# Sliding-window attention: the value products of four query tiles in one block, with eight buffers of transposed probabilities

**Profile.** The page is one execution under the profiler, slowest core; times in us unless marked ns, Lnnn a source line. Parts: engine busy times, 40 slices in busy tenths (PEclk is TensorE's granted clock), DMA queues, the critical chain, the costliest instruction groups (busy, mean ns, idle before and its releaser), DMA issues.

```text
span 2564.3 us, 47672 instructions
## 1 busy us (share of the span) xinstructions
PE 2521.9 (98%) x19265; PEld 2486.0 (97%) x19265; DVE 1779.8 (69%) x2316; ACT 1129.6 (44%) x1667; POOL 250.5 (10%) x377
## 2 busy tenths in 40 slices
PE   8999999999999999999999999999999999999998
PEld 7889999999999999999999999999999999999998
DVE  8887444445444888888888887888888888887522
ACT  5566444445322555555555555333333333335321
POOL 2121221122000001000000001100000000000000
PEclk9999999999999999999999999999999999999999
DMA  6321222222322345555555557986456646323331
GB/s 209 108 58 56 93 86 93 84 87 88 133 83 83 110 161 213 196 183 184 189 196 196 184 181 256 341 271 222 145 169 228 204 123 218 101 64 95 114 107 44
DMA packets 222315, 381.66 MB, mean 149 GB/s; under 512 B 17696, under 2 KB 153504, under 8 KB 220192
## 3 DMA queue, kind: packets, MB, share of 16 engines
q1 hardware_dynamic: 181936, 211.40, 26.4%
q0 software_dynamic: 38992, 166.42, 17.5%
q10 hardware_dynamic: 1184, 0.92, 0.1%
HBM read 293.01 MB, written 85.66 MB: 148 GB/s over the span
## 4 chain that ended last, share of the span: by engine, by line
PE 58%; DMA 1%; DVE 1%; SPq 1%; issue 0%; ACT 0%; POOL 0%; ACTq 0%; DVEq 0%
PE tile L726 34%; PE misc L726 15%; PE tile L633 8%; PE misc L633 1%; DMA raw<-in_w 1%; SPq L599 1%; DMA dop<-hid_operands 0%; PE misc L818 0%; DVE o_lo L2119 0%; PE misc L861 0%; DVE acc L1758 0%; ACT o_hi L1141 0%; DVE acc L1756 0%; DVE dop L2202 0%; DVE raw L2145 0%
## 5 line engine op out<-in xcount | busy, mean ns | idle before, releaser
L1141 ACT ACTIVATE o_hi<-raw 128x1024 fp32r<-128x1024 f32 x427 | 452.0, 1060 | 685.8 <-PE tile L726 230.5
L2119 DVE TENSOR_TENSOR o_lo<-raw,o_hi 128x1024 fp32r<-128x1024 f32 x427 | 522.2, 1223 | 177.0 <-ACT o_hi L1141 175.8
L633 PE MATMUL tile<-x_hi,w_hi 128*128 128x288 f32 (+1 forms) x2144 | 485.1, 304 | 0.9 <-DVE acc L1865 0.4
L633 PE MATMUL tile<-x_hi,w_lo 128*128 128x288 f32 (+1 forms) x2144 | 468.0, 296 | 0.0
L633 PE MATMUL tile<-x_lo,w_hi 128*128 128x288 f32 (+1 forms) x2144 | 467.0, 296 | 0.0
L726 PE MATMUL misc<-dop,o_hi 128*128 128x288 f32 x2048 | 412.9, 296 | 3.4 <-DVE acc L2177 2.7
L726 PE MATMUL tile<-t_r,o_hi 128*128 128x288 f32 x1856 | 370.3, 295 | 1.4 <-ACT c_two L1141 0.8
L633 PEld LDWEIGHTS tile<-x_hi,w_hi 128*128 128x128 f32 (+1 forms) x2144 | 341.9, 188 | 9.7 <-issue 5.9
L633 PEld LDWEIGHTS tile<-x_lo,w_hi 128*128 128x128 f32 (+1 forms) x2144 | 345.8, 188 | 1.3
L633 PEld LDWEIGHTS tile<-x_hi,w_lo 128*128 128x128 f32 (+1 forms) x2144 | 345.5, 187 | 1.3
L726 PEld LDWEIGHTS misc<-dop,o_hi 128*128 128x128 f32 x2048 | 328.2, 188 | 5.0 <-issue 4.1
(11 more groups left out here) (309 smaller groups left out, 3651.8 us busy)
## 6 DMA issues: line engine op xcount, KB each, us to landing
w_raw<-in_w SPq DMA_DIRECT2D x150, 512.0 KB, 3.6
raw<-in_w SPq DMA_DIRECT2D x512, 128.0 KB, 2.8
dop<-hid_operands POOLq DMA_DIRECT2D x56, 1152.0 KB, 8.6
raw<-in_w SPq DMA_DIRECT2D x116, 512.0 KB, 4.5
hid_operands<-x_hi POOLq DMA_DIRECT2D x29, 1008.0 KB, 5.0
hid_operands<-x_lo POOLq DMA_DIRECT2D x29, 1008.0 KB, 6.8
h_rows<-acc POOLq DMA_DIRECT2D x8, 1152.0 KB, 4.9
acc<-h_rows POOLq DMA_DIRECT2D x6, 1152.0 KB, 8.1
```

Source lines behind the costliest of these rows:

```text
L633: ins = nc.tensor.matmul(dst[:, h, :], w, x[:, h * HALF:(h + 1) * HALF], start=first and a == 0, stop=last and a == 2)
L1141: return nc.scalar.activation(out, in_, func, scale=scale)
L2119: V.tensor_tensor(o_lo[g % 3][:, :], raw[n % 2][SOURCE[s]][:, :], o_hi[g % 3][:, :], ALU.subtract)\
```

**Timings so far.**

| | before |
|---|---|
| time, median of 3 runs | 2564.83 us (2564.14 to 2566.44) |
| profiled execution, own time | 2565.85 us |
| its span | 2564.3 us |
| TensorE busy | 2521.9 us (98%) |
| VectorE busy | 1779.8 us (69%) |
| ScalarE busy | 1129.6 us (44%) |
| TensorE busy in 185 to 225 us, two sliding pairs | 39.01 of 40.00 us |
| VectorE busy in the same stretch | 31.67 of 40.00 us |

**Computes.**

```python
def sink_attention(q, k, v, mask, sinks):
    s = jnp.einsum("bnqhgd,bnkhd->bnhgqk", q, k, preferred_element_type=jnp.float32) * ATTN_SCALE
    if mask is not None:
        s = jnp.where(mask[:, :, None, None], s, -jnp.inf)
    sink = sinks.astype(jnp.float32).reshape(1, 1, N_KV_A, Q_PER_KV, 1, 1)
    m = jnp.maximum(jnp.max(s, axis=-1, keepdims=True), sink)
    e = jnp.exp(s - m)
    p = e / (jnp.sum(e, axis=-1, keepdims=True) + jnp.exp(sink - m))
    return jnp.einsum("bnhgqk,bnkhd->bnqhgd", p.astype(v.dtype), v)
```

**Modification.** For the sliding pairs the value products of query tiles 0 and 1 leave slot 7 and join those of tiles 2 and 3 in slot 11. The transposed probabilities `s_pt` get eight buffers in place of four, so that all eight steps are held until slot 11, and the copies of steps 4 to 7 no longer wait for value products of the same pair. The eight buffers take the spare memory under the weight ring, where the probabilities `s_p` were, and `s_p` takes the place of `s_pt`. The FoX pairs keep their slots and four buffers.

```diff
-VALUES_AT = {7: (0, 1), 11: (2, 3), 13: (4,)}
+VALUES_AT = {"swa": {11: (0, 1, 2, 3), 13: (4,)}, "fox": {7: (0, 1), 11: (2, 3), 13: (4,)}}
+BUFFERS = {"swa": 8, "fox": 4}
...
         w_lo = sb("w_lo", [128, RING, 1024], f32r, ring)
         spare = ExitStack()
-        s_p = sb("s_p", [128, 4, 2 * 128 + 1], f32, spare)
+        s_pt = sb("s_pt", [128, 8, 256], f32, spare)
         spare.close()
         f_pt = sb("f_pt", [128, 4, 512], f32, spare)
...
         sv = sb("sv", [128, 6, 128], f32, swa)
-        s_pt = sb("s_pt", [128, 4, 256], f32, swa)
+        s_p = sb("s_p", [128, 4, 2 * 128 + 1], f32, swa)
         cos_t = sb("cos_t", [128, TOK], f32, swa)
...
-                for qt in VALUES_AT.get(j, ()):
+                for qt in VALUES_AT[kind].get(j, ()):
                     s = min(2 * qt + 1, STEPS - 1)
                     pe.wait_ge(turn_out, lin(g0 + s + 2, i, dg))
...
-                            probs = pt[0:keys, (2 * qt + head) % 4, 128 * k:128 * k + 128] if qt < 4 else \
+                            probs = pt[0:keys, (2 * qt + head) % BUFFERS[kind], 128 * k:128 * k + 128] if qt < 4 else \
                                 f_pt5[0:keys, half] if k == 4 else pt[0:keys, 0, 128 * k:128 * k + 128][:, half]
...
                     act.wait_ge(turned, lin(g0 + s + 3, i, dg))
-                    act.wait_ge(weighed, lin(g0 + (2 if s < 4 else 6 if s < 8 else 10), i, dg))
+                    act.wait_ge(weighed, lin(g0 + (2 if s < BUFFERS[kind] else 6 if s < 8 else 10), i, dg))
                     width = turn_width(kind, qt)
-                    ins = copy(pt[:, s % 4, 0:width], turn_ps[:, 0:width])
+                    ins = copy(pt[:, s % BUFFERS[kind], 0:width], turn_ps[:, 0:width])
```

**Estimate beforehand.** The prediction took VectorE to pace seven of eight sliding pairs: 7 x 0.69 = 4.8 us more, less some 0.4 us in the last pair and half a microsecond between pairs, about +4.0 us: 2568.8 us, 8 in 10 between 2563.5 and 2571.5.

**After the run.** About level: a run takes 0.17% more time than it did.

| | before | after |
|---|---|---|
| median, 22 runs each | 2565.82 us | 2569.41 us |
| ratio | | 1.0017 (95%: 1.0011 to 1.0023) |
| span of the profiled execution | 2564.3 us | 2568.1 us |
| first score of the first sliding pair to the first value transposes behind the last | 188.55 us | 191.56 us |

The medians differ by 3.6 us of 2566, 0.14%; the ratio is 1.0017, and its interval leaves out 1. The last line of the table is read from TensorE's timeline (96.97 to 285.52 us before, 97.44 to 289.00 us after): 3.0 of the 3.8 us by which the two spans differ arise there.

A forecast was written before the change was run, and what follows sets the result against it.

The forecast's parts named there:

- VectorE paces the middle of a pair: Sliding pairs: after the first few steps VectorE and ScalarE set the pace; VectorE's row maximum waits for TensorE 24 of 72 times.
- the block is free ahead of the wait and paid behind it: Middle sliding pair: 0.80 us saved ahead of TensorE's wait only lengthens its idle; the records added behind it cost time.
- The price of the longer block: Merged value block on TensorE, behind the wait for VectorE: twelve more records cost about 0.69 us in each of seven pairs.
- The freed time: TensorE, middle pair: the 0.80 us saved ahead of the wait should only make the idle 0.50 us longer.
- the delay that vanishes between pairs: Waits between sliding pairs: another half a microsecond of the added time may vanish there.
- The last pair: Last sliding pair, VectorE less busy: ScalarE's copy waits 1.31 us for the value block; merging may gain some 0.4 us.
- Faster by way of one entry and exit less: Sliding pairs, if TensorE sets the pace: saves some 0.3 us a pair, about 2562 us; chance of faster 0.11.

**Why the prediction was right.**

The main cause: in the sliding pairs the early value block had stood in time in which TensorE would else have waited for VectorE, and the change moved it behind the last such wait, where its matmuls cost 0.65 us a pair. Slots are the places, counted from 0, between the projection's products at which a pair's attention work is put; in a middle pair TensorE's last wait for VectorE stands ahead of slot 10, the early block stood in slot 7, and the merged block stands in slot 11. The two traces put 3.0 us on the sliding pairs (188.55 us before, 191.56 us after), and the medians differ by 3.6 us (ratio 1.0017, 1.0011 to 1.0023), against a forecast of +4.0 us and 2568.8 us; 2569.41 us was measured.

The total alone says little, for the stated range, 2563.5 to 2571.5 us, holds the time of before as well. Part of the closeness is luck: for the sliding pairs the sum was 1.0 us too high, and some of that was made up outside of them, where the spans of the two profiled executions differ by another 0.8 us, 0.47 us of it ahead of the first pair, with no cause shown.

Point by point:

- That VectorE paces the middle of a pair was right. Its row maxima lie 1.81, 1.70 and 1.82 us apart in a middle pair before and after. With VectorE relieved of most of the query turning, a middle pair of the kernel before went from 20.40 to 19.70 us, and merging the blocks made it shorter, 19.69 to 19.34 us, in place of longer, 20.40 to 21.05 us.
- That the block is free ahead of the wait and paid behind it was right in size too. A middle pair takes 20.4 us with the early block in slot 7 (eight buffers alone, 20.39 to 20.46 us), 20.7 us with it in slot 9, where 0.66 us of a wait is left for it, 21.4 us in slot 10, behind the last wait, where all of its 0.98 to 1.00 us is paid, and 21.05 us merged into slot 11, which saves one entry and one exit.
- The price of the longer block, forecast at 0.69 us from twelve records at the distance that twelve and sixteen records gave, was 0.65 us.
- The freed time, I wrote, would lengthen the wait of 0.50 us ahead of slot 10. It did not: that wait kept its 0.50 us, and new waits of 0.20 and 0.36 us appeared ahead of slots 8 and 9, nearer to where the block had been. For the sum this is the same.
- The term that was mis-sized is the delay that vanishes between pairs: half a microsecond was forecast, about 1.2 us was measured. Seven pairs have the longer block behind their last wait, as forecast, but what pairs 0 and 1 lose is taken up in pairs 1 and 2, so that only five of the distances grow. VectorE is still busy with the forget gates at the start of pairs 1 and 2, and TensorE's waits there shrank from 0.76 to 0.31 us and from 0.82 to 0.29 us. Seven times 0.65 us, less 1.2 us and less the 0.36 us of the last pair, gives the 3.0 us measured. The wait of 0.88 us at the start of the last pair absorbed nothing: it was 0.88 us again, because it follows VectorE's work on the queries, which had moved along.
- The last pair, where VectorE has no queries to turn, gained 0.36 us; 0.4 us was forecast, but for another reason. I had named ScalarE's copy, which waited 1.31 us for the value block. Once that pair had begun, TensorE had no wait in it before the change, so an earlier copy had nothing to give; the gain is that of one entry and one exit less.
- Faster by way of one entry and exit less was the rival. It is what happens in the last pair, and in pairs whose VectorE work is cut, 0.35 us each. The trace shows the price: the weight load sits idle for about 0.17 us on entering a block of 64-column products and about as long on leaving it, after the change 16 entries and 2.7 us in place of 24 and 4.0 us. The Trainium skill, page "TensorEngine Tiling (Array Packing)", section "Tiling Modes", says that a change of tiling mode drains TensorE. The stops at the blocks fit this, but no run here shows that it is their cause: in the kernel before, the weights of the sample's transposes go from 128 to 64 columns at 182.06 us and back to 128 at 182.12 us, and from float32r to float32, with 0.02 us of idle time at most, and the 0.17 us come only behind them, ahead of the value products.
- The places of the buffers cost nothing in the sliding pairs: with eight buffers and the exchanged places, and the value products left where they were, the sliding stretch took 188.56 and 188.62 us against 188.55 us. The whole launch gave a ratio of 1.0019 (1.0005 to 1.0033) in one set of runs and 1.0000 (0.9991 to 1.0009) in another. What lengthens some executions outside of the sliding pairs, those of the kernel before too, stays open.

**What to carry to other kernels.**

An engine that is 98% busy by the page can still be paced by another in one stage; whether a move pays is read from the waits ahead of and behind the place, not from the share. Work may be moved freely as long as the waits for the pacing engine behind its new place have room for it; what doesn't fit is paid, and behind the last wait all of it is (0, 0.3 and 1.0 us a pair here, for slots 7, 9 and 10). So a merge that saves an entry pays after the pacing engine was relieved, as was run here; made ahead of the last wait it should cost nothing, which was not run. Where the total moves by less than its scatter, the distance between like marks in the trace decides what the times can't: here the first score of each pair, whose distances agreed to 0.04 us between the kernel before and the two profiles of the eight buffers alone.

**What the runs showed of the hardware that was not expected.**

TensorE's clock fell in pair 1 of the changed kernel and cost nothing. The windows view, 125 to 145 us, after and then before (busy time of PE, PEld, DVE, ACT, POOL, then granted clock, DMA share and GB/s):

```profile
125.00:145.00 20.00, 17.37 (x127) 15.62 (x125) 17.29 (x36) 9.98 (x28) 1.14 (x1) 0.83 0.06 14
```

```profile
125.00:145.00 20.00, 15.87 (x130) 13.70 (x130) 17.29 (x35) 10.60 (x27) 2.20 (x2) 1.00 0.09 26
```

The granted clock is 0.83 in the mean, that is, part of the stretch at the lower level of 1.2 GHz. TensorE had waited 1.52 us just ahead, but 1.54 us before the change too, where the clock held. Nor is it the missing early block behind that wait: with the early block in slot 10 the wait was 1.56 us, no block followed it either, and the clock held at 1.00; with the block in slot 9 it fell, to 0.66 in 135 to 140 us. Why it falls no run tells. The pair took 26.32 us against 26.27 us: VectorE sets its pace, with 17.29 us busy in both, and the slower products fitted into TensorE's wait ahead of slot 10, which shrank from 1.49 to 0.27 us.

In the second profiled execution of the eight buffers alone, which took 2571.25 us, ScalarE stood idle in the MLP, some 950 us into the span, ahead of one instruction for 6.3 us, with nothing in the profile that it waited for; before, this was 2.6 us. The waits of 935 to 975 us, that execution and then before:

```profile
ACT f_blk L1488 <- issue: 6.3, 1, 6.3
```

```profile
ACT f_blk L1487 <- issue: 2.6, 1, 2.6
```

TensorE lost 5.65 us of these 40 us there (34.35 us busy against 40.00 us). The profiled execution with the early block in slot 10, 2576.71 us, had the same stop with 5.3 us. It is in none of the forecasts, and no run here tells what it is.
